# Moving four V projections between the first attention scores, exponentials by whole bank, and one pass for two softmaxes, in an eight-core HGRN2 and differential-attention step

## The chip, the cores and the metric

The kernel is one program on the 8 cores of one Trainium2 chip. Each core works on its own part of the prompt and on one sample sequence, and no core waits for another. The metric is the device time in microseconds (us) of the slowest core, as the median of several executions. Before the change it is 747.42 us (three executions, 744.88 to 748.72).

## What is computed

One decoder layer for a prompt of 2048 tokens with 16 meta tokens in front, and for eight sample tokens, each with a paged cache of 8192 keys and values:

```python
xn = rms_norm(h, norm_w[l]); proj = xn @ w_in[l]          # rq, rf, ri, rg | aq, ak, av, ag
o_rec = rms_norm(hgrn2_scan(rq, k_in, ri, log_f, S0)) * silu(rg)
s = einsum('bqhcd,bkhcd->bhcqk', q, k) * Dh ** -0.5       # c = 0, 1: two scores of a head
p = softmax(where(mask, s, -inf), axis=-1)
a = p[:, :, 0] - lam * p[:, :, 1]
o_att = rms_norm(a @ v, subln_w) * (1 - lam_init) * silu(ag)
y = rms_norm(h + concat([o_rec, o_att]) @ w_out, final_norm_w)
```

There are four recurrent heads and four attention heads; an attention head has two scores of width 64 and values of width 128. The new keys, values and states are outputs too.

## The kernel before, in words

**Layout.** A core owns 256 prompt tokens (with the sample token and the meta tokens, 273 columns, `OWN`). It recomputes the keys and values of up to 1792 earlier tokens, in 7 prefix blocks of 256 (`NBLK`, `BLK`); a core with fewer earlier tokens computes the same blocks on filler, whose sums are given the weight 0 (`core[:, C_BLOCK:]`) and whose values are scaled to 0 (`vscale`). Projections are made in float16 with split operands, three products each, so a round of `project` has 24 matmuls of 512 columns for V, or 48 of 256 columns for K.

**Order.** Every engine's order is written out by hand, with semaphores between the engines. The kernel has these stages: norms and the own projections; the first pass over the 7 blocks (forget gates and inputs of the recurrence); the second pass over the 7 blocks; eight attention tiles; the output projection.

**The second pass.** TensorE does for each block g `round_("K", g, 0)`, `level(2g)`, `round_("K", g, 1)`, `level(2g+1)`, `round_("V", g, 0)`, `round_("V", g, 1)` (L388 within `project`). `level` (L484) is the recurrence's own part. ScalarE evicts the high halves of K (L860) and all of V (L889), VectorE the low halves of K (L1271, `low_keys`). In block 5 the recurrence's outputs (`own_outputs`, L502 to L505) and state (`own_state`, L513) come in. `own_outputs(0)` waits for the semaphore `oq`, which VectorE raises after the tiles of block 4 (L1526, L1527). `own_outputs(1)` waits for `o_ev`, which VectorE raises after the tiles of block 5 (L1531). In block 6 come `recurrence_norms` (L563), which wait for ScalarE's square (L1047), and `own_state_sum` (L522).

**The paged cache.** GpSimd gathers tiles of 128 partitions by 1024 elements (512 KB) into a ring of four (`RING`, L1648). VectorE reduces one tile at a time: two instructions for keys (L1306, L1307), eight for values (L1320). `K_STEPS` and `V_STEPS` say how many tiles are reduced after `low_keys` of each block. After the last one VectorE updates the state (L1540) and adds up the sample's output (L1545).

**Attention.** The eight tiles (`STEPS`: head h, half t of the own tokens) have two scores each, so n runs from 0 to 15. In step n:

- TensorE makes `scores(n)` in four banks and 16 meta columns of a fifth (L672, L673, mask L695), each bank after ScalarE has read the one of step n-1 (`p_bank`, `p_meta`). Then it multiplies values of an earlier step (`values`, L726), at n = 9 and 13 it sums squares for a head's norm (`head_norm`, L733), and it transposes probabilities (`turns`, L703). At n = 1 it also makes the sample's output (`d_out`, L548, L549), after VectorE's L1545.
- VectorE takes the negated maximum over the banks in pieces (`maximum`, L1555 to L1562), and ends with the semaphore `m_done`.
- ScalarE waits for `m_done` and makes the exponentials (`weights`): one instruction for the 16 meta columns (L1069), seven for blocks of 256 (L1072), one for the own columns (L1077), each with its sum. Then it copies transposed probabilities (L1097), and at some n it splits an output weight (L809). GpSimd and VectorE make the low halves of those weights (L1672, L1673, L1169).
- VectorE then does half of an earlier tile's `difference`: four small instructions for the two sums (L1570 to L1573, with the first half only), one pass that scales the second softmax (L1576) and one that scales the first and adds them (L1577).

The probabilities lie in three buffers in turn, `Pw[s % 3]`: the normed inputs' buffer `xb`, the cache ring, and the slot of the V weights. At n = 2 ScalarE therefore waits for `d_acc` (the ring is free).

Near the start VectorE does a row of small set-up instructions (L1344 to L1356), after which it signals `lam_in`; ScalarE waits for it (L965) before it splits the second weight (L814).

## Time and profile before

| what | value |
|---|---|
| median of three executions | 747.42 us (744.88 to 748.72) |
| the profiled execution's own time | 749.18 us |
| its span, first to last instruction, slowest core (6) | 747.4 us |
| spans of the eight cores | 731.3 to 747.4 us |
| TensorE busy | 622.1 us (83%) |
| VectorE busy | 505.5 us (68%) |
| ScalarE busy | 300.1 us (40%) |
| GpSimd busy | 95.1 us (13%) |
| mean granted TensorE clock | 0.915 of 2.4 GHz |

The profile is of one execution. It lists for every engine when an instruction started and how long it took, what an engine waited for, and the chain of work that ended last. The granted clock is a share of full speed: 1 is 2.4 GHz and 0.5 is 1.2 GHz. Busy times of matmuls are modelled, and one matmul overlaps the next, so the distance from one start to the next is the better price. A matmul in float32 stands as two records.

### The profile page before, as it was taken

What the parts mean: (1) busy time and instruction counts of PE and PEld (TensorE: products, weight loads), DVE (VectorE), ACT (ScalarE), POOL (GpSimd) and SP (SyncE); (2) the same over time, 40 slices, a digit from 0 to 9 for tenths busy, and PEclk for the clock granted to TensorE, in tenths of its full rate; (3) what the DMA queues carried; (4) which work ended last, traced back from release to release, by engine and by line L of the source; (5) the groups of instructions that cost most, each with busy time, mean ns of one, the idle gap of its engine ahead of it and who ended that gap; (6) DMA issues with size and microseconds to landing.
All of it is one profiled execution on the core that took longest, in us unless ns stands there. A gap on an engine that the chain in (4) does not pass through costs nothing.

```text
span 747.4 us, 9535 instructions; the slowest of 8 cores (731.3 to 747.4 us)
## 1 busy us (share of the span) xinstructions
PE 622.1 (83%) x3689; PEld 396.1 (53%) x3689; DVE 505.5 (68%) x870; ACT 300.1 (40%) x654; POOL 95.1 (13%) x78
## 2 busy tenths in 40 slices
PE   0429697799989989988786599899979889898896
PEld 0328343247537545454464557666756336656685
DVE  3534529995996699853587576887856388978623
ACT  4354122845663665342011001102103558887532
POOL 0200000110111011100124010322320012322000
PEclk9978898899999999999999689999989658999998
DMA  4573711444385253341145122625540300211101
GB/s 132 180 242 114 221 75 56 135 162 155 97 255 176 79 169 112 142 161 67 41 130 196 30 75 96 225 88 186 208 141 0 113 0 29 61 40 57 57 2 56
DMA packets 21935, 85.22 MB, mean 114 GB/s; under 512 B 2545, under 2 KB 4209, under 8 KB 19074
## 3 DMA queue, kind: packets, MB, share of 16 engines
q1 hardware_dynamic: 12674, 51.05, 21.4%
q0 software_dynamic: 9216, 33.56, 13.6%
q8 instruction: 29, 0.48, 0.3%
q14 instruction: 16, 0.13, 0.1%
HBM read 73.52 MB, written 11.09 MB: 113 GB/s over the span
## 4 chain that ended last, share of the span: by engine, by line
PE 48%; DVE 28%; ACT 10%; issue 7%; DMA 7%; DVEq 0%; ACTq 0%
PE PS L388 30%; DMA wst<-wall 3%; PE PS L754 3%; DVE W_all L1172 3%; DVE xo_all L1320 3%; ACT region L821 3%; PE PS L726 2%; DVE ring L1306 2%; PE PS L484 2%; PE PS L673 2%; PE PS L672 2%; DVE dsm L1555 2%; DMA ring<-kcache,pg 1%; ACT W_all L814 1%; DVE ssum L1184 1%
## 5 line engine op out<-in xcount | busy, mean ns | idle before, releaser
L388 PE MATMUL PS<-W_all,xb 128*128 128x512 f16 x1008 | 229.8, 386 | 0.0
L388 PEld LDWEIGHTS PS<-W_all,xb 128*128 128x128 f16 x1008 | 100.7, 100 | 120.3 <-issue 9.8
L1648 POOL DMA_INDIRECT ring<-kcache,pg x32 | 36.1, 1129 | 363.0 <-DVE sc L1307 332.5
L388 PE MATMUL PS<-xo_all,W_all 128*128 128x257 f16 (+1 forms) x576 | 70.5, 286 | 12.1 <-DVE xo_all L1343 12.1
L388 PE MATMUL PS<-xb,W_all 128*128 128x256 f16 x672 | 78.4, 279 | 0.0
L388 PEld LDWEIGHTS PS<-xb,W_all 128*128 128x128 f16 x672 | 67.3, 100 | 10.2
L388 PEld LDWEIGHTS PS<-xo_all,W_all 128*128 128x128 f16 x576 | 58.4, 102 | 24.8 <-DVE xo_all L1343 12.9
L1320 DVE SCALAR_TENSOR_TENSOR xo_all<-ring,sc,xo_all 128x128 f32<-128x128 f32 x248 | 67.9, 346 | 5.2 <-DMA ring<-vcache,pg 2.4
L1172 DVE SCALAR_TENSOR_TENSOR W_all<-wst,small,W_all 128x512 f16<-128x512 f32 x64 | 44.8, 746 | 31.8 <-ACT W_all L814 31.8
L860 ACT ACTIVATE region<-PS 64x512 f16<-64x512 f32 (+1 forms) x36 | 19.7, 549 | 86.6 <-PE PS L388 86.4
L814 ACT ACTIVATE W_all<-wst,small 128x512 f16<-128x512 f32 x64 | 41.7, 707 | 30.5 <-DMA wst<-wall 30.4
L1648 POOL DMA_INDIRECT ring<-vcache,pg x32 | 34.7, 1085 | 116.0 <-DVE xo_all L1320 79.9
L672 PE MATMUL PS<-region,Q 128*128 128x512 f16 (+3 forms) x104 | 35.4, 341 | 11.6 <-ACT ring L1072 2.0
L889 ACT ACTIVATE region<-PS,small 128x512 f32<-128x512 f32 x14 | 9.6, 687 | 88.1 <-PE PS L388 88.1
L388 PE MATMUL PS<-W_all,xo_all 128*128 128x512 f16 (+1 forms) x144 | 35.0, 406 | 10.8 <-DVE region L1199 7.3
L1306 DVE TENSOR_TENSOR ring<-ring,qbc 128x1024 f32<-128x1024 f32 x32 | 39.0, 1218 | 4.3 <-DMA ring<-kcache,pg 4.2
L726 PE MATMUL PS<-xo_all,region 128*128 128x128 f32 (+1 forms) x264 | 38.4, 302 | 2.9 <-ACT xo_all L1097 2.9
L1271 DVE SCALAR_TENSOR_TENSOR region<-PS,region 64x512 f16<-64x512 f32 (+1 forms) x36 | 22.9, 635 | 25.3 <-ACT region L860 24.6
L1307 DVE TENSOR_REDUCE sc<-ring 128x16 f32<-128x1024 f32 x32 | 39.0, 1220 | 1.1
L726 PEld LDWEIGHTS PS<-xo_all,region 128*128 128x128 f32 (+1 forms) x264 | 35.3, 212 | 4.6 <-ACT xo_all L1097 3.2
L673 PE MATMUL PS<-region,QL 64*128 64x512 f16 (+3 forms) x104 | 35.2, 338 | 0.0
L417 PE MATMUL PS<-ssum,ones 128*128 128x256 f32 (+1 forms) x16 | 6.7, 506 | 34.2 <-DVE ssum L1184 34.2
(254 smaller groups left out, 902.7 us busy)
## 6 DMA issues: line engine op xcount, KB each, us to landing
wst<-wall SPq DMA_DIRECT2D x40, 512.0 KB, 4.4
region<-xg SPq DMA_DIRECT2D x7, 1024.0 KB, 7.2
x_halves_scratch<-xb SPq DMA_DIRECT2D x7, 1024.0 KB, 9.1
xb<-x_halves_scratch SPq DMA_DIRECT2D x7, 1024.0 KB, 8.9
region<-xg_own SPq DMA_DIRECT2D x1, 1092.0 KB, 8.2
gate_scratch<-region SPq DMA_DIRECT2D x2, 514.0 KB, 7.8
region<-xg_own SPq DMA_DIRECT2D x1, 1028.0 KB, 5.6
yT<-region SPq DMA_DIRECT2D x2, 514.0 KB
```

The costliest lines, as they stand in the source:

```text
L388: mm = pe.matmul(out, lhsT, rhs, start=(k == 0), stop=(k == 3 * DC - 1), skip_group_check=True)
L672: pe.matmul(out, Q2[:, hh, qs], K2[:, hh, first:first + w], start=start, stop=False, skip_group_check=True)
L673: return pe.matmul(out, QL[rows, h, qs], K2[rows, hh, first:first + w], start=False, stop=True, skip_group_check=True)
L726: mm = pe.matmul(PS[:, 7, 0:P], V[0:rows, v, h * P:(h + 1) * P], at[0:rows], start=(i == 0 and u == 0), stop=(i == 4))
L754: mm = pe.matmul(PS[:, OBANK[b], 0:NQ], x[:, c, ws], y[:, c, :], start=(c == 0 and y is yh and x is wh), stop=(c == DC - 1 and x is wl), s ...
L814: e = act.activation(hi[:, c, :], wst[:, n % 2, c, :], ACT.Copy, scale=nww[:, 2 * q + c:2 * q + c + 1])
L1172: e = ve.scalar_tensor_tensor(out=lo[:, c, :], in0=wst[:, n % 2, c, :], scalar=nww[:, 2 * q + c:2 * q + c + 1], in1=hi[:, c, :], op0=ALU.m ...
L1271: e = ve.scalar_tensor_tensor(out=keys(to, g, j, c), in0=half(PS[:, n % BANKS, :], rows, g), scalar=UNX, in1=keys(rows, g, j, c), op0=ALU. ...
L1306: link(ve.tensor_tensor(t, t, qbc[:, :].unsqueeze(1).to_broadcast([P, 2, G]), ALU.mult))
L1307: ve.tensor_reduce(sc[:, 2 * j:2 * j + 2, :].rearrange("p a c -> p (a c)"), tile_of(j).rearrange("p (a d) -> p a d", d=64), X, ALU.add).th ...
L1320: e = ve.scalar_tensor_tensor(out=vacc[:, xs_], in0=tile_of(j)[:, xs_], scalar=w, in1=vacc[:, xs_], op0=ALU.mult, op1=ALU.add)
L1648: pool.indirect_dma_start(out=tile_of(j), out_offset=None, in_=src, in_offset=bass.IndirectOffsetOnAxis(ap=pg[:, u:u + 1], axis=0)).then_i ...
```

## The change

The V projections of blocks 5 and 6 leave the second pass. They become four `late_values(k)`, one after each of `scores(0)` to `scores(3)`, into banks 5 and 6. VectorE evicts them (`keep_late`) after `maximum(1)`, `maximum(2)` and `maximum(3)`. In block 5 `own_outputs(0)` and `own_state` now stand ahead of `round_("K", 5, 1)`; in block 6 `recurrence_norms(0)` stands ahead of `round_("K", 6, 1)`, and so does the square on ScalarE. Two tiles of cached values go from block 5 to block 1. The buffers of probabilities change places, and a fourth is used for the first tile.

The exponentials are taken by bank: one for the meta columns, three of 512, and one of 384 or 512. The own columns now lie ahead of the meta columns. Block weights are replaced by five bank weights `bankw`, made by seven linked small instructions near the start. (Filler in a half-filled bank is a repeat of the meta tokens, and the fifth weight takes it off again.)

The combination is `p1 + (nlam * sum1 / sum2) * p2`, in one pass without the division by `sum1`. The head's norm takes that scale out again, if its epsilon is multiplied by `sum1` squared: this is `eps2`, spread to columns by a second matmul in `head_norm`.

```diff
-    ROUNDS += [("K", _g, 0), ("K", _g, 1), ("V", _g, 0), ("V", _g, 1)]
+    ROUNDS += [("K", _g, 0), ("K", _g, 1)]
+    if _g < NBLK - 2:
+        ROUNDS += [("V", _g, 0), ("V", _g, 1)]
-V_STEPS = {("2", 1): 4, ("2", 2): 6, ("2", 3): 6, ("2", 4): 6, ("2", 5): 6, ("2", 6): 4}
+V_STEPS = {("2", 1): 6, ("2", 2): 6, ("2", 3): 6, ("2", 4): 6, ("2", 5): 4, ("2", 6): 4}
...
-        Pw = [xb[:, :].bitcast(F32), ring[:, :], W_all[:, 4 * DC * G:].bitcast(F32)]
+        Pw = [ring[:, :], xb[:, :].bitcast(F32), W_all[:, 4 * DC * G:].bitcast(F32), W_all[:, 2 * DC * G - 64:4 * DC * G].bitcast(F32)]
+        def probs(s):
+            return Pw[(s - 1) % 3] if s else Pw[3]
...
-                round_("K", g, 1)
-                if g == MAXIMUM_AT + 1:
-                    d_sums()
-                if g < 4:
-                    level(2 * g + 1)
-                round_("V", g, 0)
                 if g == 5:
                     own_outputs(0)
                     own_state(0)
                     own_state(1)
                 if g == 6:
                     recurrence_norms(0)
-                round_("V", g, 1)
+                round_("K", g, 1)
+                if g == MAXIMUM_AT + 1:
+                    d_sums()
+                if g < 4:
+                    level(2 * g + 1)
+                if g < NBLK - 2:
+                    round_("V", g, 0)
+                    round_("V", g, 1)
...
+            def late_values(k):
+                g, j = LATE[k]
+                if k >= 2:
+                    pe.wait_ge(vl_ev, k - 1)
+                project(PS[:, 5 + k % 2, :], "V", slice(0, G), halves(g), slice(P * j, P * j + P), True).then_inc(vl_full, 1)
             def turn(s, i):
+                if s == 0 and i < 2:
+                    pe.wait_ge(vl_ev, 3 + i)
...
-                pe.matmul(PS[:, 4, P:P + NQ], ones[:, :], ssum[:, 0:NQ], start=True, stop=True).then_inc(e_ss, 1)
+                pe.wait_ge(eps_made, h + 1)
+                pe.matmul(PS[:, 4, P:P + NQ], ones[:, :], ssum[:, 0:NQ], start=True, stop=False, skip_group_check=True)
+                pe.matmul(PS[:, 4, P:P + NQ], ones[:, :], epsd[:, h % 2, :], start=False, stop=True, skip_group_check=True).then_inc(e_ss, 1)
...
-                for k in range(NBLK):
-                    e = act.activation(dst[:, BLK * k:BLK * k + BLK], PS[:, k // 2, BLK * (k % 2):BLK * (k % 2) + BLK], ACT.Exp,
-                                       bias=b, scale=0.125, accum_out=sums[:, c, k:k + 1])
-                    if k % 2:
-                        e.then_inc(p_bank, 1)
+                for k in range(4):
+                    v = G if k < 3 else BLK + w
+                    act.activation(dst[:, G * k:G * k + v], PS[:, k, 0:v], ACT.Exp, bias=b, scale=0.125,
+                                   accum_out=sums[:, c, k:k + 1]).then_inc(p_bank, 1)
...
+            link(ve.tensor_tensor(small[:, 56:60], there[:, :, 0], there[:, :, 1], ALU.subtract))
+            link(ve.tensor_copy(bankw[:, 0:3], there[:, 0:3, 0]))
...
+            link(ve.tensor_scalar(bankw[:, 4:5], small[:, 56:57], -float(BLK // META), 1.0, ALU.mult, ALU.add))
...
-                link(ve.tensor_scalar_mul(p2, p2, arw[:, 1:2]))
-                ve.scalar_tensor_tensor(out=p1, in0=p1, scalar=arw[:, 0:1], in1=p2, op0=ALU.mult, op1=ALU.add).then_inc(a_done, 1)
+                ve.scalar_tensor_tensor(out=p1, in0=p2, scalar=arw[:, 0:1], in1=p1, op0=ALU.mult, op1=ALU.add).then_inc(a_done, 1)
+                if part == 0:
+                    ve.tensor_scalar(eps2[:, t:t + 1], asl[:, 0:1], asl[:, 0:1], EPS, ALU.mult, ALU.mult).then_inc(e2_made, 1)
...
+                for k in ((), (0,), (1,), (2, 3))[n] if n < 4 else ():
+                    keep_late(k)
+                if n % 4 == 0 and n:
+                    output_eps(n // 4 - 1)
```

ScalarE's waits change with it: for n = 4 and n = 6 it waits until all four late projections are made, since their inputs and weights lie in the buffers that it then fills.

## Rows read from the trace of the kernel before

**Rows 1.** Spans and mean granted clock of the cores

```profile
core 6: 747.4 us, clock 0.915
```

**Rows 2.** Windows of core 6: length, busy (instructions) by engine, clock, DMA share, GB/s

```profile
582.60:609.90 27.30, 22.97 (x75) 10.47 (x75) 15.56 (x33) 12.49 (x58) 0.00 (x0) 0.51 0.14 47
609.90:620.10 10.20, 9.82 (x38) 6.17 (x36) 7.94 (x14) 8.41 (x37) 2.35 (x1) 0.50 0.00 0
620.10:701.60 81.50, 71.97 (x434) 46.41 (x432) 68.65 (x123) 64.84 (x239) 21.74 (x9) 0.98 0.18 56
```

**Rows 3.** Chain of waits near the start: start us, us, what

```profile
30.30 0.17 DVE small L1356
30.49 0.20 ACT small L965
...
30.79 1.23 ACT W_all L814 x2
```

**Rows 4.** Timeline of VectorE, second pass: start, us, line, shapes, [idle before]

```profile
452.51 1.40 DVE L1271 SCALAR_TENSOR_TENSOR region<-PS,region 64x512 f16<-64x512 f32 x2 [5.05 <-ACT region L860]
...
478.76 2.19 DVE L1320 SCALAR_TENSOR_TENSOR xo_all<-ring,sc,xo_all 128x128 f32<-128x128 f32 x8 [2.41 <-DMA ring<-vcache,pg]
```

**Rows 5.** Timeline of TensorE, blocks 5 and 6

```profile
522.02 10.64 PE L388 MATMUL PS<-xb,W_all 128*128 128x256 f16 x96
...
537.68 0.59 PE L502 MATMUL PS<-W_all,S_ 128*128 128x256 f32 x2
...
540.75 5.34 PE L388 MATMUL PS<-W_all,xb 128*128 128x512 f16 x24
...
549.89 1.19 PE L502 MATMUL PS<-W_all,S_ 128*128 128x256 f32 x2 [3.79 <-DVE RQ L1531]
...
554.29 11.35 PE L388 MATMUL PS<-xb,W_all 128*128 128x256 f16 x96
```

**Rows 6.** Timeline of VectorE, blocks 5 and 6

```profile
529.23 1.22 DVE L1527 TENSOR_TENSOR W_all<-kO,W_all 128x1024 f32<-128x1024 f32 x1
...
533.93 1.39 DVE L1271 SCALAR_TENSOR_TENSOR region<-PS,region 64x512 f16<-64x512 f32 x2 [2.06 <-ACT region L860]
...
568.34 9.07 DVE L1320 SCALAR_TENSOR_TENSOR xo_all<-ring,sc,xo_all 128x128 f32<-128x128 f32 x32
```

**Rows 7.** Timeline of ScalarE, the square of block 6

```profile
566.90 1.06 ACT L1047 ACTIVATE W_all<-RQ 128x1028 f32<-128x1028 f32 x1
```

**Rows 8.** Timeline of ScalarE, first exponential of step 0

```profile
585.71 0.27 ACT L1069 ACTIVATE xb<-PS,dsm 128x16 f32<-128x16 f32 x1 [4.84 <-DVE dsm L1562]
```

**Rows 9.** Timeline of TensorE, attention steps 1 to 4

```profile
591.48 0.58 PE L548 MATMUL PS<-ones,xo_all 128*128 128x1 f32 x2
...
595.58 0.20 PE L672 MATMUL PS<-region,Q 128*128 128x16 f16 x1
...
609.85 0.22 PE L672 MATMUL PS<-region,Q 128*128 128x16 f16 x1
```

**Rows 10.** Groups by form, 400 to 747 us: busy us, mean ns, idle before

```profile
L1072 ACT ACTIVATE xb<-PS,dsm 128x256 f32<-128x256 f32 x42 | 19.2, 487 | 0.0
...
L1097 ACT ACTIVATE xo_all<-PS 128x512 f32<-128x512 f32 x28 | 16.0, 635 | 6.5 <-PE PS L703 6.5
...
L733 PE MATMUL PS<-ssum,ones 128*128 128x257 f32 x8 | 2.6, 412 | 1.2 <-ACT ring L1069 0.7 <-ACT xb L1069 0.4
...
L1577 DVE SCALAR_TENSOR_TENSOR xb<-xb,dsm 128x912 f32<-128x912 f32 x2 | 2.3, 1169 | 0.1
...
L1576 DVE TENSOR_SCALAR xb<-xb,dsm 128x1024 f32<-128x1024 f32 x3 | 2.3, 778 | 0.1
```

**Rows 11.** Timeline of VectorE, attention steps 6 to 11

```profile
624.88 1.51 DVE L1576 TENSOR_SCALAR ring<-ring,dsm 128x1040 f32<-128x1040 f32 x1
...
666.96 1.96 DVE L1577 SCALAR_TENSOR_TENSOR ring<-ring,dsm 128x912 f32<-128x912 f32 x1
```

**Rows 12.** Timeline of TensorE, after the last score

```profile
701.62 3.00 PE L726 MATMUL PS<-xo_all,region 128*128 128x128 f32 x16 [2.94 <-ACT xo_all L1097]
```

More of the change, by code:

```diff
@@ L77 @@
 ROUNDS += [("K", "own", h) for h in range(H)] + [("V", "own", t) for t in range(3)]
+LATE = [(_g, _j) for _g in (NBLK - 2, NBLK - 1) for _j in range(2)]
 for _g in range(NBLK):
-    ROUNDS += [("K", _g, 0), ("K", _g, 1), ("V", _g, 0), ("V", _g, 1)]
+    ROUNDS += [("K", _g, 0), ("K", _g, 1)]
+    if _g < NBLK - 2:
+        ROUNDS += [("V", _g, 0), ("V", _g, 1)]
 RND = {k: n for n, k in enumerate(ROUNDS)}
@@ L128, in key_tiles @@
 def key_tiles(t):
-    return [(P * n, P, n) for n in range(PRE // P)] + [(PRE + META + P * u, P, 15 + u) for u in range(t + 1)] + [(PRE, META, 14)]
+    return [(P * n, P, n) for n in range(PRE // P)] + [(PRE + P * u, P, 15 + u) for u in range(t + 1)] + [(PRE + P * (t + 1), META, 14)]
 UNITS = 5
@@ L185, in build @@
         lbt = small[:, 24:28]
+        vscale = small[:, 40:48]
         W_all = sb("W_all", [P, 3 * 2 * DC * G + 64], F16)
@@ L254, in build @@
         sqR, rsR, gtR = (s0w[:, n * NY:(n + 1) * NY] for n in range(3))
-        Pw = [xb[:, :].bitcast(F32), ring[:, :], W_all[:, 4 * DC * G:].bitcast(F32)]
+        Pw = [ring[:, :], xb[:, :].bitcast(F32), W_all[:, 4 * DC * G:].bitcast(F32), W_all[:, 2 * DC * G - 64:4 * DC * G].bitcast(F32)]
         AT = xof[:, DC * OWN - 2 * G:].rearrange("p (b n) -> p b n", b=2)
         ATM = xof[0:META, DC * OWN - 2 * G - P:DC * OWN - 2 * G]
-        sums2 = dsm[:, 100:136].rearrange("p (s c b) -> p s c b", s=2, c=2)
+        sums2 = dsm[:, 100:120].rearrange("p (s c b) -> p s c b", s=2, c=2)
+        bankw = small[:, 48:53]
+        eps2 = dsm[:, 186:188]
+        epsd = cst[:, C_MASK:C_MASK + 2 * NQ].rearrange("p (b t) -> p b t", b=2)
         asm = dsm[:, 136:154]
@@ L702, in turn @@
                 for u, (c0, rows, _) in enumerate(unit_tiles(STEPS[s][1], i)):
-                    mm = pe.transpose(PS[0:rows, 5 + i % 2 if i < 4 else 5, u * P:(u + 1) * P], Pw[s % 3][:, c0:c0 + rows], ident)
+                    mm = pe.transpose(PS[0:rows, 5 + i % 2 if i < 4 else 5, u * P:(u + 1) * P], probs(s)[:, c0:c0 + rows], ident)
                 mm.then_inc(at_full, 1)
@@ L765, in _ @@
                     d_out()
+                if n < len(LATE):
+                    late_values(n)
                 if n >= 4:
@@ L889, in evict @@
                 act.activation(dst, src, ACT.Copy, scale=scale).then_inc(free_act, 1)
-            vscale = small[:, 40:48]
             def split_queries():
@@ L1047, in _ @@
                     act.activation(sqR, OH, ACT.Square).then_inc(r_sq, 1)
+                evict("K", g, 1)
                 for j in range(2):
-                    evict("V", g, j)
+                    if g < NBLK - 2:
+                        evict("V", g, j)
                     if g == 6:
@@ L1061, in weights @@
                     act.wait_ge(d_acc, 1)
+                if n in (4, 6):
+                    act.wait_ge(vl_full, len(LATE))
                 if c == 0 and s >= 3:
@@ L1115, in head_scales @@
                             act.wait_ge(w_lo_pool, WTILES)
-                        link(act.activation(RS[h], PS[:, 4, P:P + NQ], ACT.Ln, bias=epsc, scale=1.0 / P))
+                        link(act.activation(RS[h], PS[:, 4, P:P + NQ], ACT.Ln, scale=1.0 / P))
                 for h in heads:
@@ L1596, in mean @@
                     ve.wait_ge(ss_st, 16)
-                ve.tensor_scalar(RS[h], PS[:, 4, P:P + NQ], 1.0 / P, EPS, ALU.mult, ALU.add).then_inc(e_ms, 1)
+                ve.tensor_scalar(RS[h], PS[:, 4, P:P + NQ], 1.0 / P, None, ALU.mult).then_inc(e_ms, 1)
             def low_y(h):
```

44 lines of the change are left out of this document (29 added, 15 removed).

## The prediction

> **What bounds the kernel now.** I read the spans of the cores first. Core 6 ends last, at 747.4 us [rows 1], and all numbers below are from its trace. Then the windows of the late stages [rows 2]. The reader should see three things there. From 582.6 to 609.9, which is attention steps 0 to 3, TensorE runs at a mean clock of 0.51, so at the lower of its two levels, 1.2 GHz, although the matmuls fill 23.0 of 27.3 us. Step 4 (609.9 to 620.1) is the same and takes 10.2 us. From 620.1 to 701.6, the eleven steps 5 to 15 with the wait at their end, the clock is nearly full (0.98) and the three engines stand close together: TensorE 72.0, VectorE 68.7 and ScalarE 64.8 of 81.5 us. So no engine alone bounds attention. Each step goes round a ring: scores, maximum, exponentials, and the banks free again for the next scores.
>
> Then I read the timelines of blocks 5 and 6, because four V rounds leave there. TensorE is not simply full. It waited 3.79 us for VectorE ahead of `own_outputs(1)` and went on at half clock [rows 5], and VectorE ended the stage with four tiles of 2.27 us each (9.07 us from 568.34) [rows 6]. The first exponential starts at 585.71 and had waited for VectorE's maximum [rows 8]. So what ends this stage is VectorE's tiles, which stand behind `low_keys`, which stand behind the K rounds. The V rounds are cover for TensorE and lie on that path only where they stand ahead of a K round.
>
> **Part 1, set-up.** Seven linked small VectorE instructions are added between the constants and `lam_in`. The chain of waits runs through exactly this place: a small VectorE instruction at 30.30 hands over to ScalarE at 30.49, and the weight split follows at 30.79 [rows 3]. One small linked instruction therefore costs about 0.2 us (30.30 to 30.49, the nearest rows), and seven cost 1.4. VectorE idles right behind, but that is no cover, since it idles for ScalarE, which waits for `lam_in`. Ends: 0 (a later transfer hides it) to 1.6. I take **+1.4**. The first gathers start as much later, but their tiles are not used before the first pass.
>
> **Part 2, two tiles to block 1.** VectorE does 2 x 2.27 = 4.5 us more ahead of `low_keys` of block 2, where it had waited 5.05 us for ScalarE [rows 4]. That idle time covers it if the tiles have landed. In block 2 the sixth tile of a burst came 2.41 us late [rows 4], and the new fifth and sixth of block 1 can be as late. Ends: -0.3 and +2.4, I take **+0.4**. GpSimd's queue only follows the ring.
>
> **Part 3, blocks 5 and 6, to the first exponential.** The path in full, with today's clock times:
> - `oq` comes when L1527 ends, at 530.45 [rows 6]. K(5,0) ends at about 527.3 (half of the 96 matmuls) [rows 5], so TensorE now waits 3.2 us, where today K(5,1) and a V round cover this.
> - `own_outputs(0)` and `own_state`: 3.07 us at full clock (537.68 to 540.75) [rows 5]. The 3.79 us wait today was followed by half clock, where `own_outputs(1)` alone took 4.40 (549.89 to 554.29) [rows 5]. Between 3.1 and 6.1, I take 4.3: 534.8.
> - K(5,1), 5.3: 540.1. From the end of a K(5,1) round to the start of the tiles today: 532.5 to 535.3, which is ScalarE's eviction and `low_keys` (1.39 from 533.93) [rows 5, 6]: 2.9, so 543.0. VectorE idles some 8 us here.
> - Four tiles 9.1: 552.1. Copy, wait and `own_outputs(1)` at half clock, as today from 549.05 to 554.29: 5.3, so 557.4. TensorE stood still for about 12 us, from 540 to 553, with nothing left to cover it.
> - K(6,0) 5.3 and 0.8 for the half clock at its start (96 matmuls took 11.35 instead of 10.64) [rows 5]: 563.5. Now `recurrence_norms(0)` waits for the eviction of K(6,0) and the square, 1.06 us [rows 7]: 2.4 and 0.9 for the norms: 566.8.
> - K(6,1) 5.3, then 2.9, then four tiles 9.1: 584.1. From there to the first exponential today takes 8.3 us (577.4 to 585.71) [rows 6, 8], of which I count 3.4 as waits for TensorE's norms and first scores, done by then: 4.9, and 0.7 for half clock somewhere on the way: 589.7.
>
> Today it is 585.71 [rows 8]. So although 20.7 us of matmuls have left TensorE (24 matmuls in 5.2 us, four times), the first exponential starts **+4.0** later. Ends: -0.5 (full clock throughout) to +7.
>
> **Part 4, steps 0 to 3.** Today from the first exponential to the scores of step 4 takes 24.1 us (585.71 to 609.85) [rows 8, 9]. After: `scores(1)` 4.9 from the first exponential, paced by ScalarE; `d_out` 2.8 (today at half clock 4.1, 591.48 to 595.58 [rows 9], at full clock half of it, and I take a value between); a late round 5.2: 12.9. Then `scores(2)`, late, `scores(3)`, late: a score at full clock is 3.3 (an estimate: 5.4 at half clock today, of which the weight loads do not scale), so 2 x (3.3 + 5.2) = 17.0. Then the eviction of the last late round and the turns, 1.4. Sum 31.3, so **+7.2**. Only `late_values(0)` is hidden, since TensorE there waits for the first maximum. The others are in line: each score comes later than ScalarE could have taken it. VectorE's four evictions of 0.7 us lie in its idle time.
>
> **Part 5, step 4 at full clock.** The dense late rounds bring the clock back before step 4. That step took 10.2 us at half clock, a step at full clock takes 72.0 / 11.3 = 6.4 of TensorE's time [rows 2]: **-3.9**.
>
> **Part 6, steps 5 to 15.** ScalarE: eight exponentials of 256 go as four of 512. A 256 one repeats every 0.45 us (487 ns, overlapping the next, and its sum read). A copy of 512 is 635 ns [rows 10] and repeats, with a sum read, every 0.67. So 3.95 becomes 2.95, 1.0 us less in each step. Bounds: 512 columns cannot be under 0.6 nor above 2 x 0.45 = 0.9. VectorE: the scaling pass of 0.78 us goes [rows 10], against 0.1 to 0.2 us for `eps2` and the spread: 0.6 less. Neither is the bound afterwards. TensorE needs its 72.0 us, plus one more matmul pair for each of two head norms (0.41 us a record [rows 10], so about 0.5 each): 73.0. Today 9.5 us are lost above its busy time. I leave 2.8: the wait after the last score, which was 2.94 and of which two turned copies and the exponentials stay [rows 12], less half of what else is left. 75.8 against 81.5: **-5.7**. Ends: 0 (the ring stays tied elsewhere) and -9 (no wait left).
>
> A second thing in these rows is that VectorE was at times held: the 1040-element scaling took 1.51 us, while 1024 elements take 0.78, and a combination of 912 elements took 1.96, not 1.17 [rows 10, 11]. In both cases GpSimd was at work on output weights. I leave these holds in the sum as part of TensorE's remaining waits. The Trainium skill (SBUF — State Buffer, Who interferes with whom) says that VectorE and GpSimd contend for one shared port pair when VectorE runs in a two-port mode, as `tensor_scalar` can, and also when it has two inputs in SBUF while GpSimd reads. By that rule the hold does not leave with the scaling pass, as the combination that stays has two such inputs, and the rows show it held too. If both kinds were gone, part 6 would gain some 1 us more.
>
> **Part 7, tail.** Two more head norms with a second matmul pair, about **+0.7**. The output projection is untouched.
>
> **Sum.** 1.4 + 0.4 + 4.0 + 7.2 - 3.9 - 5.7 + 0.7 = +4.1 us, so a span of 751.5 for 747.4. The profiled execution itself took 749.18 us, 1.8 above the median of 747.42 (0.2%), with those 1.8 outside the span. I put the difference on the median: **751.5 us**. About 0.5% (3.7 us) is what a measurement of this kernel can tell from no change.
>
> **Rivals.**
> - *The late rounds fit into the holes (faster).* TensorE is idle or at half clock for most of 582 to 620. If the first exponential starts where it did (part 3 at 0) and the full clock holds from step 1 on, part 4 is TensorE's own work: three scores of 3.3, three late rounds of 5.2, `d_out` 2.1 and the turns 1.4 are 29.0, so +4.9. The sum is 1.4 + 0.4 + 0 + 4.9 - 3.9 - 5.7 + 0.7 = -2.2, and with part 6 at its end of -9 it is -5.5: 742 to 745. For it speaks the 0.51 clock [rows 2]. Against it: VectorE's tiles, behind `low_keys`, wait for a K round that now stands behind `oq`. It decides if the first exponential starts before 586. Chance 0.14.
> - *The gain of the shorter steps and the loss ahead of them cancel (no difference).* Parts 3 and 4 come to +7 together instead of +11.2, because the holes in block 5 cost less clock than I take, and the rest is as above: 747.4 + 1.8 + 7.0 - 3.9 - 5.7 + 0.7 = 747.3. Chance 0.24.
> - *The idle time costs more clock (slower still).* After the 12 us hole, the wait for the norms and the wait after `late_values(0)`, TensorE may run at 1.2 GHz through most of blocks 5, 6 and step 1. Then `own_outputs(0)` costs 6.1, `d_out` 4.1 and one K and one late round 3 us more each: +9 on parts 3 and 4, 757 to 760. For it: a 3.79 us hole was enough today [rows 5]. The Trainium skill (TensorE: Matmul & The Clock Gate, A second HAM failure mode: psum-queue depth-cycling) says that small idle gaps while matmul groups cycle through PSUM banks make the clock go back and forth; by that rule steps 5 to 15, which cycle through banks, would lose the full clock as well. The trace shows 0.98 there, with gaps, so I leave it out of the forecast. Chance 0.22.
> - *The gathered tiles are late in block 1.* Part 2 at +2.4 moves the whole to 753.5; it is inside the range.
>
> **How the numbers follow.** The forecast, 748 to 755, has 0.40, and 0.14 of this lies below 751.2. Faster by over 0.5% (below 743.7): the first rival, 0.14. Within 0.5%: the second, 0.24, and the lower part of the forecast, 0.14, so 0.38. Slower: the upper part of the forecast, 0.26, and the third, 0.22, so 0.48. The range of 743.5 to 759 leaves out about one tenth on each side: the better end of part 6 under the first rival, and the worse ends of parts 3 and 2 together under the third.
>
> **What would show it.** In the changed profile: the first L1069 at about 589 to 591 plus 1.8; a hole of about 12 us in TensorE's timeline ahead of the second `own_outputs`, with half clock behind it; the scores of step 4 about 12 us later than today; eleven steps in about 76 us, with ScalarE near 54 us busy there; L965 at about 31.9. If the hole is missing or shorter than 6 us, part 3 is wrong. If ScalarE still ends each step, part 6 is wrong. If step 5 starts with the clock at half, part 5 is wrong.

## The result, and the profile after

The changed kernel took 764.65 us (median of four executions, 759.85 to 769.26); the kernel before took 746.74 us beside it. The ratio is 1.0239, with a 95% interval of 1.0173 to 1.0305, so the change made the kernel slower. The forecast was 751.5 and the range ended at 759.0. The profile is of the execution that took 766.66 us. In the other three the slowest core belonged to a pair of neighbouring cores, or to two, with a mean clock of 0.893 to 0.904 against 0.927 to 0.939 on the rest, a slower state that some executions of other kernels here show too, the one before among them. In three later measurements of the same kernel (below) 24 of 26 executions took 749.95 to 758.55 us and two took 771.74 and 793.29. There the ratio was 1.0066, 1.0053 and 1.0078.

The spans of the cores in the profiled execution are the first thing to read, as they were before [rows 1]:

```profile
core 0: 744.3 us, clock 0.930
core 1: 748.5 us, clock 0.926
core 2: 741.3 us, clock 0.930
core 3: 744.4 us, clock 0.928
core 4: 740.8 us, clock 0.930
core 5: 744.8 us, clock 0.928
core 6: 759.1 us, clock 0.922
core 7: 764.9 us, clock 0.925
```

Six cores end between 740.8 and 748.5, against 732.0 to 742.7 for the same six before. Cores 6 and 7 end 10.6 and 16.4 us after the longest of them, with a mean clock that is hardly lower. Where they lose this is seen in TensorE's timeline of core 7, at the end of the round K(2,0):

```profile
444.53 3.98 PE L399 MATMUL PS<-xb,W_all 128*128 128x256 f16 x35
449.48 0.49 PE L399 MATMUL PS<-xb,W_all 128*128 128x256 f16 x3 [0.96 <-issue]
452.00 0.56 PE L399 MATMUL PS<-xb,W_all 128*128 128x256 f16 x2 [2.04 <-issue]
453.27 0.37 PE L399 MATMUL PS<-xb,W_all 128*128 128x256 f16 x1 [0.72 <-issue]
454.52 1.68 PE L399 MATMUL PS<-xb,W_all 128*128 128x256 f16 x7 [0.88 <-issue]
```

In the middle of one round, where no instruction waits for a semaphore, TensorE stands still and starts again, with starts 1.25 or 2.5 us apart. "issue" says that the profile shows nothing it waited for. The same happens near 482, 513 and 540 us, and on core 6 at almost the same places of the program (two of them within `level` there), and on no other core. Counted along TensorE's matmul records, the four stops begin at 2016, 2201, 2377 and 2518 on core 7 and at 2020, 2206, 2382 and 2519 on core 6, so at most 5 records apart. In time from each core's start they lie 4.5, 4.3, 2.6 and 2.5 us apart. So they follow the place in the program rather than a moment. The trace also holds the transfers that bring instructions: between 430 and 560 us they took 0.31 to 1.42 us on core 7 and 0.31 to 1.63 on core 0, so none of them was slow. TensorE's waits put down to issue add up to 17.6 us on core 7 between 420 and 550. From `low_keys(1,0)` to `low_keys(5,0)` the two cores take 124.6 and 123.7 us, the other six 100.9 to 106.0; before, cores 6 and 7 took 104.8 and 100.7.

**The change without the gaps.** The third measurement shows it on core 6, the core of the prediction, which is again the last one:

```profile
core 6: 751.6 us, clock 0.922
```

That is 4.2 us more than the 747.4 [rows 1]. TensorE's timeline of blocks 5 and 6, with ScalarE's first exponential and TensorE's first late round (the lines that answer to [rows 5, 8]):

```profile
522.44 5.40 PE L399 MATMUL PS<-xb,W_all 128*128 128x256 f16 x48
530.91 0.70 PE L513 MATMUL PS<-W_all,S_ 128*128 128x256 f32 x2 [3.07 <-DVE W_all L1559]
...
535.75 5.40 PE L399 MATMUL PS<-xb,W_all 128*128 128x256 f16 x48
553.78 1.19 PE L513 MATMUL PS<-W_all,S_ 128*128 128x256 f32 x2 [12.63 <-DVE RQ L1563]
554.76 0.64 PE L514 MATMUL PS<-W_all,iO 128*128 128x128 f32 x2
...
566.60 2.08 PE L574 MATMUL PS<-W_all,ones 128*128 128x257 f32 x4 [2.37 <-ACT W_all L1069]
...
584.90 7.96 PE L399 MATMUL PS<-W_all,xb 128*128 128x512 f16 x24
```

```profile
591.01 0.27 ACT L1096 ACTIVATE W_all<-PS,dsm 128x16 f32<-128x16 f32 x1 [10.93 <-DVE dsm L1594]
...
591.28 0.68 ACT L1100 ACTIVATE W_all<-PS,dsm 128x512 f32<-128x512 f32 x1
...
591.94 0.68 ACT L1100 ACTIVATE W_all<-PS,dsm 128x512 f32<-128x512 f32 x1
```

TensorE waits 3.07 us for `oq`, then 12.63 us for VectorE's copy of the first outputs, and runs at half clock behind it (0.64 us for a pair of L514, where the first pair took 0.38). Then it waits 2.37 for the square. The first late round takes 7.96 us, not 5.34, at a mean clock of 0.66. An exponential of 512 columns is 0.68 us long and repeats every 0.66.

VectorE in the same stretch (answers to [rows 6]):

```profile
542.42 1.39 DVE L1294 SCALAR_TENSOR_TENSOR region<-PS,region 64x512 f16<-64x512 f32 x2 [10.14 <-ACT region L885]
543.85 9.06 DVE L1343 SCALAR_TENSOR_TENSOR xo_all<-ring,sc,xo_all 128x128 f32<-128x128 f32 x32
552.94 0.69 DVE L1563 COPY RQ<-PS 128x512 f32<-128x512 f32 x1
```

VectorE idles 10.14 us for the eviction of K(5,1), works off four tiles, and only then makes the copy for which TensorE has stood still since 541.

The windows from the first exponential to the scores of step 4, of step 4, and from step 5 to the wait after the last score (answers to [rows 2], whose first window began 3.1 us ahead of the first exponential; columns as there):

```profile
591.00:624.95 33.95, 33.54 (x149) 15.97 (x147) 15.71 (x31) 12.56 (x41) 0.00 (x0) 0.90 0.07 25
624.95:630.55 5.60, 5.60 (x39) 3.70 (x36) 4.33 (x12) 1.44 (x5) 2.35 (x1) 1.00 0.01 1
630.55:704.90 74.35, 69.66 (x439) 45.59 (x436) 61.85 (x125) 56.67 (x159) 22.64 (x9) 1.00 0.20 61
```

In the first window TensorE is full (33.54 of 33.95 us), so the late rounds are in line, and the clock is 0.90 instead of 0.51. Step 4 takes 5.60 us instead of 10.20. The eleven steps behind take 74.35 instead of 81.50.

### The profile page after: what moved, and what is told of

The parts are those of the page before. It is cut to its first block, busy times and chain, and to the rows that moved or that the text cites. A ratio compares the mean times of both kernels' runs of the same rounds, so it can differ in the third digit from the quotient of the medians.

```text
span 764.9 us, 9431 instructions; the slowest of 8 cores (740.8 to 764.9 us)
## 1 busy us (share of the span) xinstructions
PE 619.9 (81%) x3697; PEld 395.8 (52%) x3697; DVE 498.3 (65%) x882; ACT 282.0 (37%) x522; POOL 95.9 (13%) x78
## 4 chain that ended last, share of the span: by engine, by line
PE 52%; DVE 25%; issue 10%; ACT 7%; DMA 6%; DVEq 0%; SPq 0%; ACTq 0%
PE PS L399 32%; PE PS L777 3%; PE PS L495 3%; PE PS L747 3%; DVE W_all L1195 3%; DVE ring L1329 3%; PE PS L685 2%; ACT region L846 2%; PE PS L684 2%; DMA region<-xg 2%; DVE xb L1215 2%; PE PS L724 1%; DMA wst<-wall 1%; DMA ring<-kcache,pg 1%; ACT xb L866 1%
## 5 line engine op out<-in xcount | busy, mean ns | idle before, releaser
L399 PEld LDWEIGHTS PS<-W_all,xb 128*128 128x128 f16 x1008 | 100.9, 100 | 121.7 <-issue 12.0
L399 PE MATMUL PS<-xb,W_all 128*128 128x256 f16 x672 | 83.6, 284 | 17.6 <-issue 17.6
L399 PEld LDWEIGHTS PS<-xb,W_all 128*128 128x128 f16 x672 | 67.9, 102 | 27.2 <-issue 16.2
L1343 DVE SCALAR_TENSOR_TENSOR xo_all<-ring,sc,xo_all 128x128 f32<-128x128 f32 x248 | 67.9, 346 | 8.1 <-issue 5.4
L399 PEld LDWEIGHTS PS<-xo_all,W_all 128*128 128x128 f16 x576 | 57.8, 101 | 24.0 <-DVE xo_all L1366 12.7
L1195 DVE SCALAR_TENSOR_TENSOR W_all<-wst,small,W_all 128x512 f16<-128x512 f32 x64 | 44.8, 746 | 30.9 <-ACT W_all L839 30.9
L747 PE MATMUL PS<-xo_all,region 128*128 128x128 f32 (+1 forms) x264 | 34.3, 280 | 2.1 <-ACT xo_all L1120 2.1
L1587 DVE TENSOR_REDUCE dsm<-PS 128x1 f32<-128x1024 f32 x16 | 19.5, 1221 | 22.8 <-PE PS L685 22.0
L846 ACT ACTIVATE region<-region 128x2048 f32<-128x2048 f32 (+1 forms) x8 | 31.5, 3942 | 7.5 <-DMA region<-xg_own 6.6
L684 PE MATMUL PS<-region,Q 128*128 128x512 f16 (+3 forms) x104 | 32.0, 308 | 1.9 <-ACT W_all L851 1.5
L747 PEld LDWEIGHTS PS<-xo_all,region 128*128 128x128 f32 (+1 forms) x264 | 31.3, 191 | 3.8 <-ACT xo_all L1120 2.4
```

What stands on the lines that cost most here:

```text
L399: mm = pe.matmul(out, lhsT, rhs, start=(k == 0), stop=(k == 3 * DC - 1), skip_group_check=True)
L684: pe.matmul(out, Q2[:, hh, qs], K2[:, hh, first:first + w], start=start, stop=False, skip_group_check=True)
L747: mm = pe.matmul(PS[:, 7, 0:P], V[0:rows, v, h * P:(h + 1) * P], at[0:rows], start=(i == 0 and u == 0), stop=(i == 4))
L846: act.activation(squares_of(n).rearrange("p t c -> p c t"), stage(n), ACT.Square).then_inc(sq_done, 1)
L1195: e = ve.scalar_tensor_tensor(out=lo[:, c, :], in0=wst[:, n % 2, c, :], scalar=nww[:, 2 * q + c:2 * q + c + 1], in1=hi[:, c, :], op0=ALU.m ...
L1343: e = ve.scalar_tensor_tensor(out=vacc[:, xs_], in0=tile_of(j)[:, xs_], scalar=w, in1=vacc[:, xs_], op0=ALU.mult, op1=ALU.add)
```

## Experiments

Every kernel ran beside the kernel before on the same chip: e1 to e4 on one chip, e5 to e8 on a second, e9 to e12 on a third, e13 to e15 on a fourth. The time of the kernel before was 748.41, 751.64, 748.16 and 750.17 us there. So kernels of different chips are compared by their ratios or by a stage, and blocks 1 to 4 took 1 to 4 us more on the second chip, whatever the kernel. The table has, for the profiled execution of each, the mean over the eight cores of four stages, in us: from `low_keys(1,0)` to `low_keys(5,0)` (blocks 1 to 4), on to the first exponential (blocks 5, 6), on to the first exponential of step 5 (steps 0 to 4), and on to that of step 15 (steps 5 to 14).

```
kernel                     blocks 1-4  blocks 5,6  steps 0-4  steps 5-14
before                          102.8        54.9       38.6        71.0
changed, 1st                    108.1        58.2       43.3        66.0
changed, 2nd (e5)               106.3        56.7       42.5        66.0
changed, 3rd (e11)              102.6        58.7       43.5        66.0
changed, 4th (e13)              102.5        58.3       43.5        66.0
e1  no late rounds              103.0        55.0       37.3        66.0
e7  e1, banks only              106.7        55.7       37.9        69.5
e8  e1, one pass only           104.2        54.6       38.5        69.4
e2  late rounds only            103.2        57.7       46.1        72.9
e3  gathers back                102.9        62.2       42.2        66.0
e14 e3 again                    102.6        62.1       42.1        66.0
e4  order back                  103.2        46.0       42.7        66.0
e9  e1, tiles moved             102.7        48.4       37.5        66.0
e6  two late                    106.1        46.1       40.9        66.0
e12 e6, set-up late             102.6        44.8       42.4        66.0
e10 one late                    102.6        44.8       36.0        66.0
e15 e10, set-up late            103.1        44.8       36.3        66.0
```

**e1: everything but the late rounds.**

```
 for _g in range(NBLK):
-    ROUNDS += [("K", _g, 0), ("K", _g, 1)]
-    if _g < NBLK - 2:
-        ROUNDS += [("V", _g, 0), ("V", _g, 1)]
+    ROUNDS += [("K", _g, 0), ("K", _g, 1), ("V", _g, 0), ("V", _g, 1)]
...
-V_STEPS = {("2", 1): 6, ... ("2", 5): 4, ("2", 6): 4}
+V_STEPS = {("2", 1): 4, ... ("2", 5): 6, ("2", 6): 4}
```

> The changed kernel with the four V rounds, the order of own_outputs and norms, and the gathered tiles as before; whole-bank exponentials and the one-pass combination stay. Theory (the late rounds cost, the rest gains; TensorE's stalls on cores 6 and 7 belong to the moved gathers): set-up +1, blocks 5 and 6 and steps 0 to 4 near 0, steps 5 to 15 -5 to -6, so 741 to 744 us, and no pair of cores over 10 us longer than the others. Rival (the stalls come with something else in the change, or from the chip): one pair of cores still 12 to 25 us longer, 755 or more.

742.98 us against 748.41, ratio 0.9899 (0.9816 to 0.9982). As the theory said: nothing moves ahead of step 0, and the steps 5 to 14 are 5.0 us shorter. So the cost of the change lies in what e1 takes back together: the late rounds, the order around them and the moved tiles.

**e2: the late rounds and the new order, with the old exponentials and combination.** The edit puts back the nine exponentials, L1576 and the norms, and drops the set-up.

> The changed kernel with exponentials of 256 and the two-pass combination as before; the late V rounds, the new order in blocks 5 and 6 and the moved gathers stay, the seven set-up instructions are gone. Theory: on cores without stalls +3.3 to the first exponential, +6 to +8 to step 4, nothing gained after step 5, so about +9 on before (755), and about 770 with the stalls of cores 6 and 7. Rival (whole-bank exponentials are what makes steps 0 to 4 late): under 750 without stalls.

762.27 us, ratio 1.0152 (1.0065 to 1.0239), so 13.9 us more, where 9 were expected. Blocks 5 and 6 lose 2.8 us and steps 0 to 4 7.5, about as expected, but what had been taken as unchanged loses 1.9 in steps 5 to 14 and 2.4 behind them. Why the old exponentials fare worse behind the late rounds than before was not tried.

**e3: the gathered tiles back in block 5.** Only `V_STEPS` as in e1.

> The changed kernel with four gathered tiles in block 1 and six in block 5, as before. Theory (moving two gathers forward makes their traffic meet TensorE's instruction or operand traffic, and cores 6 and 7 stall for that): no matmul gap inside a round on any core, all cores within 12 us of each other; the two tiles in block 5 make the wait ahead of the second own_outputs 17 us instead of 12.6, so 753 to 756. Rival (the stalls have another cause): gaps of 1 and 2 us inside rounds again on a pair of cores, 765 to 770.

754.32 us against 748.41, ratio 1.0076 (1.0045 to 1.0108), with no gap and no core beyond the rest. The wait ahead of the second `own_outputs` is what the sum predicts, 12.63 and two tiles:

```profile
560.01 1.19 PE L513 MATMUL PS<-W_all,S_ 128*128 128x256 f32 x2 [17.22 <-DVE RQ L1563]
```

The absent gaps seemed to speak for the gathers as their root. e5, e11 and e13 take this back.

**e4: the order as before, late rounds and all else as changed.**

```
-                if g == 5:
-                    own_outputs(0)
-                    own_state(0)
-                    own_state(1)
-                if g == 6:
-                    recurrence_norms(0)
                 round_("K", g, 1)
...
+                if g == 5:
+                    own_outputs(0)
+                    own_state(0)
+                    own_state(1)
+                if g == 6:
+                    recurrence_norms(0)
```

ScalarE's square moves back behind `evict("K", 6, 1)` in the same way.

> The changed kernel with own_outputs(0) and own_state behind K(5,1), recurrence_norms(0) behind K(6,1), and ScalarE's square behind the eviction of K(6,1), as before. Theory: low_keys(5,1) no longer waits for oq and own_outputs, so the wait of 12.6 us ahead of the second own_outputs shrinks by 6 to 8 and the first exponential comes 5 to 9 us earlier on every core: 756 to 760 if a pair stalls, 743 to 746 if none does. Rival (the path runs through VectorE's tiles alone and the order matters little): within 2 us of the changed kernel core by core.

743.33 us, ratio 0.9902 (0.9860 to 0.9944), faster than before. Blocks 5 and 6 take 46.0 instead of 58.7 us: the order alone costs 12.7, more than the 5 to 9 expected. TensorE's wait shrinks only from 12.63 to 9.56 us. So its wait was not the price. What the order back brings is that `low_keys(5,1)` comes 6.4 to 8.1 us earlier behind `low_keys(5,0)` on every core, and the last of VectorE's tiles 10.7 to 14.4 us earlier (each core against the same core of e11).

**e5, e11, e13: the changed kernel again**, unchanged, on three chips.

> The changed kernel once more, on this chip, for its spread. Theory (a pair of neighbouring cores loses 10 to 20 us in some executions of any of these kernels, and the change itself costs every core about 4): most runs 749 to 752, since e3 took 754.3 and its wait for two more tiles in block 5 is 4.4 longer; only runs in which a pair shows a clock under 0.91 or gaps inside rounds lie over 757. Rival (the change itself makes a pair stall): nearly all runs 759 to 770 again.

> The changed kernel, third measurement. Theory: 4 to 5 us over before on the same chip (ratio 1.005 to 1.007) and no gaps inside rounds, as in the second measurement; the gaps and the 15 to 20 us of one pair in the first are a disturbance of that execution. Rival (the changed kernel meets it more often than others do): a ratio of 1.01 or more again, with gaps of 1 and 2 us inside rounds on a pair of cores, while e9, e10 and e12 on the same chip show none.

> The changed kernel, fourth measurement. Theory (the stop-and-go of cores 6 and 7 in the first measurement is not the change's): ratio 1.005 to 1.007 and no gaps of over 0.5 us inside a round on any core. Rival (the change brings it, on some chips): gaps of 1 and 2 us inside rounds at the ends of K(2,0), K(3,0) and K(5,0) on a pair of cores, ratio over 1.015.

755.60 against 751.64, ratio 1.0066 (1.0040 to 1.0092); 753.19 against 748.16, 1.0053 (1.0034 to 1.0073); 754.56 against 750.17, 1.0078 (1.0050 to 1.0107). No matmul gap of over 0.3 us inside a round of the second pass on any core of the three profiles. The rivals, who expected 759 to 770 us or ratios of 1.01 and more, are out in all three. The numbers of the theories fit less well: e5 was to have most runs at 749 to 752 and had 752.8 to 758.6 (the kernel before took 751.64 on that chip), e11 is within its 1.005 to 1.007, and e13 lies a little above.

**e14: e3 once more, beside e13.**

> e3 again, beside the changed kernel on the same chip, to tell its price. Theory: the two gathered tiles that go back to block 5 cost 4.4 us in the wait ahead of the second own_outputs, less what the clock gives back; 1 to 5 us over the changed kernel, no gaps. Rival (if e13 shows gaps): e14 shows none, then the moved gathers are at their root; e14 shows them too, then they are not.

758.24 against 750.17, ratio 1.0090 (1.0050 to 1.0131). The ratio is within the interval of e13's 1.0078, so the whole can't be told from e13. In the table it loses 3.8 us in blocks 5 and 6 and gets 1.4 back in steps 0 to 4. Since e13 had no gaps, it says nothing of their root.

**e6: only block 6's V rounds late, old order.** `LATE` keeps `(6, 0)` and `(6, 1)`, and block 5 runs its V rounds where it did before.

> As e4, but only the two V rounds of block 6 are late; those of block 5 run where they ran before. Theory (late round 0 hides under the wait for the first maximum and the first exponential still comes 3.5 us earlier; the V rounds of block 5 were cover for VectorE's tiles): no gain ahead of K(6,0), -3.5 to the first exponential, steps 0 to 3 at -1 to +1, so 737 to 741. Rival (the V rounds of block 5 lie on the path, worth 6 us there): 743 to 746, slower than e4 by 3 or more.

743.22 us against 751.64, ratio 0.9898 (0.9864 to 0.9932), where 737 to 741 was expected. That is the rival's 743 to 746, but the rival also had it 3 us or more slower than e4, and the ratios are the same (0.9902 there). Blocks 5 and 6 are as short as in e4 though block 5 has its V rounds back. So the claim "no gain ahead of K(6,0)" fell: the gain there does not come from the V rounds. What e4 and e6 share ahead of K(6,0), against the kernel before, is `V_STEPS`.

**e9: e1 with the tiles moved.**

> e1 (no late rounds, old order) with six gathered tiles in block 1 and four in block 5, as in the change. Theory (the 6 us that e4 and e6 gained between K(5,1) and K(6,0) come from the two tiles that left block 5, not from late V rounds): that stage 5 to 6 us shorter than before, nothing lost in block 1, the first exponential 5 to 6 earlier, total 9 to 11 under before. Rival (the V rounds of block 5 are what made it long, or block 1 gives the time back): that stage within 2 us of before, or blocks 1 to 4 over 3 us longer.

735.34 us against 748.16, ratio 0.9828 (0.9806 to 0.9849), 12.8 us less where 9 to 11 were expected. Blocks 5 and 6 take 48.4 us, 6.5 less than before, and blocks 1 to 4 give nothing back. TensorE's timeline shows why (core 0):

```profile
533.77 5.34 PE L397 MATMUL PS<-W_all,xb 128*128 128x512 f16 x24
538.95 0.59 PE L511 MATMUL PS<-W_all,S_ 128*128 128x256 f32 x2
...
542.03 5.34 PE L397 MATMUL PS<-W_all,xb 128*128 128x512 f16 x24
547.21 0.59 PE L511 MATMUL PS<-W_all,S_ 128*128 128x256 f32 x2
...
549.41 10.64 PE L397 MATMUL PS<-xb,W_all 128*128 128x256 f16 x96
```

With two tiles fewer VectorE is ready in time, the 3.79 us wait of [rows 5] is gone, the first pair of the second `own_outputs` takes 0.59 where it took 1.19, and the K rounds of block 6 10.64 where they took 11.35. The V rounds of block 5 are the cover under which this happens.

**e10: e6 with only V(6,1) late.**

> As e6 with only V(6,1) late, run behind scores(0). Theory (late round 0 is hidden by the wait for the first maximum; late round 1 is not): half of the 3.5 us to the first exponential is kept, and steps 1 and 2 are 2 to 4 us shorter than in e6; total within 1 us of e6 or up to 2 less. Rival (both rounds are covered): 1 to 2 us slower than e6.

731.01 us against 748.16, ratio 0.9772 (0.9755 to 0.9789). The theory had the direction and much too little: 0 to 2 us less than e6 were expected. Blocks 5 and 6 lose nothing to e12 (44.8), and steps 0 to 4 are 4.9 us shorter than in e6, 6.4 shorter than in e12 (next), and 1.5 shorter than in e9, which has no late round. The one late round stands in the wait for the first maximum. In the 8 us ahead of the first exponential the mean clock was 1.00 on six cores, where e9 had 0.75 to 0.85; on cores 3 and 5 it was 0.79, and the round took 6.7 and 6.5 us. On core 4:

```profile
572.66 0.17 PE L685 MATMUL PS<-region,Q 128*128 128x16 f16 x1 [1.48 <-ACT W_all L852]
...
575.62 5.35 PE L400 MATMUL PS<-W_all,xb 128*128 128x512 f16 x24
580.81 0.17 PE L685 MATMUL PS<-region,Q 128*128 128x16 f16 x1
```

**e12 and e15: the set-up instructions behind the first maximum**, of e6 and of e10.

> As e6, with the seven set-up instructions moved from in front of lam_in to the wait behind the first maximum. Theory: ScalarE's start after lam_in comes about 1.4 us earlier, the first maximum and exponential lose nothing, and the whole is 1 to 1.5 us faster than e6. Rival (the start is hidden by later transfers): no difference from e6 in the time at block 1.

> e10 (one late V round, old order, tiles moved, whole-bank exponentials, one pass) with the set-up instructions behind the first maximum. Theory: lam_in 1.3 us earlier than in e10, nothing lost later, so 2.3 to 2.6% faster than before. Rival (the instructions cost the first steps as much): e10's ratio of 0.977.

e12 739.89 against 748.16, ratio 0.9822 (0.9786 to 0.9858); e15 730.08 against 750.17, ratio 0.9752 (0.9710 to 0.9793). In both `lam_in` is back where it was before. Whether e12 is the 1 to 1.5 us faster than e6 that it should be is not settled: the two ran on different chips, and the ratios are 0.8% apart. The instructions cost 0.3 us in steps 0 to 4 of e15. e15 is the fastest of the study, but its interval holds e10's ratio, so the gain of the moved set-up is not shown in the time.

**e7 and e8: the two halves of e1's gain.**

> e1 with the two-pass combination and its norms as before: of the change only whole-bank exponentials stay. Theory (steps 5 to 15 were held by ScalarE's nine exponentials in the ring): keeps more than half of the gain of e1, 742 to 745. Rival (VectorE's scaling pass was the longer leg): 747 to 749, as before.

> e1 with nine exponentials of 256 as before: only the one-pass combination stays, without the set-up instructions. Theory (ScalarE's leg stays as long): a gain of 1 to 3 us, 745 to 748. Rival (VectorE's leg was the longer one): nearly all of e1's gain, 742 to 744.

750.86 against 751.64, ratio 1.0002 (0.9976 to 1.0027), and 749.13, ratio 0.9990 (0.9966 to 1.0015). The theory of e7, more than half of e1's gain, fell. That of e8, a gain of 1 to 3 us, is neither shown nor refuted by its interval; its rival, nearly all of e1's gain, fell. Neither half alone gives a time that can be told from before, though together they gave 1.0%. The windows of core 6 from the first exponential of step 5 to that of step 15, in the order before, e7, e8, e1 (columns as in [rows 2]):

```profile
625.00:697.06 72.06, 65.45 (x396) 42.49 (x395) 63.30 (x112) 58.37 (x215) 21.54 (x9) 0.98 0.17 49
```

```profile
626.33:694.24 67.91, 63.61 (x400) 41.54 (x400) 61.86 (x112) 48.79 (x136) 22.06 (x9) 1.00 0.18 54
```

```profile
611.26:680.97 69.71, 65.44 (x395) 42.70 (x395) 56.64 (x111) 58.34 (x216) 21.85 (x9) 0.98 0.16 50
```

```profile
623.54:689.51 65.97, 63.36 (x401) 41.74 (x400) 55.54 (x111) 48.95 (x135) 22.43 (x9) 1.00 0.18 53
```

e7 takes 9.6 us from ScalarE and leaves VectorE at 61.86; e8 takes 6.7 from VectorE and leaves ScalarE. On this core each gives a part (4.2 and 2.4 us). In the mean of the cores it is 1.5 and 1.6 of 5.0: the ring goes on turning at the pace of the leg that is left. For e7 this mean is of two kinds: four cores took 67.9 us, one 69.4, and three 71.7 to 71.8, no less than before; why these three got nothing was not tried. With both gone, TensorE is the bound, 63.36 of 65.97, and the stage takes 66.0 us in every kernel of the table that has both.

## Why the prediction was wrong, step by step

The time was wrong, and the direction right. The step that failed is the sum itself as a forecast of the slowest core: it was built on core 6 with a term for each edit, and for blocks 1 to 4 it had only part 2, +0.4 us with +2.4 as its worse end. In the profiled execution cores 6 and 7 took 124.6 and 123.7 us there, 19.8 and 23.0 more than before, and 102.7 was the mean of the other six. No rival had such a term either: the slowest one ended at 760. In three further measurements of the same kernel the ratios were 1.0066, 1.0053 and 1.0078; the forecast's was 751.5 / 747.42, 1.0055. So the gaps are not a price that the change always pays. What starts them is open. So is what the other three executions of the first measurement lost to them: these have no trace, and their slowest cores also had the lower clock, for which the sum had no term.

By its own steps, against the third measurement (core 6, gaps absent):
- **Part 1, set-up, +1.4.** The time from the last memset ahead of it to `lam_in` grew from 0.76 to 2.06 us on every core, so +1.30; the timeline has the seven instructions from 29.14 on, 0.19 to 0.24 us apart, and `lam_in` at 31.23:

```profile
29.14 0.15 DVE L1375 TENSOR_TENSOR small<-core 128x4 f32<-128x4 f32 x1
...
30.24 0.15 DVE L1381 TENSOR_SCALAR small<-small 128x1 f32<-128x1 f32 x1
...
31.23 0.16 DVE L1388 TENSOR_TENSOR small<-par 128x4 f32<-128x4 f32 x1
```

- **Part 2, +0.4.** Blocks 1 to 4 took 102.6 us against 102.8 in the mean of the cores, so nothing; it was covered, also for the tiles' landing.
- **Part 3, +4.0.** On core 6 60.1 against 55.2 us, +4.9; in the mean +3.8. Its hole of "about 12 us" is the 12.63, the wait for `oq` 3.07 for 3.2, that for the square 2.37 for 2.4. The first exponential came at 591.01; the forecast, with parts 1 and 2, was 591.5. The path that was added up ran through the new order, K(5,1) behind `oq` and `own_outputs`, but the order was never priced by itself, and the hole without cover was not the price. e4 still has a hole of 9.56 us and is 12.7 us shorter in this stage. By the means of the table the parts are: the order +12.7 (e11 against e4), the moved tiles -6.5 (e9), the V rounds taken from block 6 -3.6 (e10 against e9) and those taken from block 5 +1.2 (e4 against e12), together the +3.8. The last one is the least sure, as e6, on another chip, took 46.1.
- **Part 4, +7.2.** Here it was +9.8 (24.14 to 33.94 us). The term that was mis-sized is the second late round: counted with 5.2 us, it took 7.64 to the next start, at a mean clock of 0.67. The clock had fallen during `d_out` (L559, L560) just ahead of it, whose matmuls have one column each. `d_out` itself took 3.20 for 2.8. The first late round was as long (7.79 to the next start), but it was not in the sum, and `scores(1)` behind it ended 4.64 us after the first exponential for the 4.9 counted. The third and the fourth took the 5.2. In the four profiles of the changed kernel the second late round took 6.5 to 8.2 us on every core. TensorE's timeline, and the windows of `d_out` and of this round (columns as in [rows 2]):

```profile
595.65 0.38 PE L559 MATMUL PS<-ones,xo_all 128*128 128x1 f32 x2
...
598.33 0.58 PE L560 MATMUL PS<-sc,region 17*128 17x1 f32 x2
598.85 7.81 PE L399 MATMUL PS<-W_all,xb 128*128 128x512 f16 x24
606.49 0.17 PE L684 MATMUL PS<-region,Q 128*128 128x16 f16 x1
...
609.78 5.35 PE L399 MATMUL PS<-W_all,xb 128*128 128x512 f16 x24
```

```profile
595.65:598.85 3.20, 3.20 (x18) 3.08 (x17) 1.60 (x4) 1.46 (x5) 0.00 (x0) 0.72 0.00 0
598.85:606.49 7.64, 7.64 (x25) 2.96 (x25) 0.82 (x2) 1.48 (x6) 0.00 (x0) 0.67 0.01 2
```

- **Part 5, -3.9.** -4.6: 10.23 to 5.60 us; the clock was back, as forecast.
- **Part 6, -5.7.** -7.1: 81.5 to 74.4 us. TensorE kept 4.7 us of waits in this stretch, as the window shows, for the 2.8 left, and its own work came to 69.7 for the 73.0 counted.
- **Part 7, +0.7.** +0.9.

The whole is +4.2 on this core for the +4.1 of the forecast, but with parts 3 and 4 at +14.7 for +11.2, and parts 5 and 6 at -11.7 for -9.6: errors of 3.5 and 2.1 us that cancel in part, and block 1 began only 0.8 us later, not 1.4. That the total agrees is luck to this extent. The first rival (late rounds fit the holes) is refuted by the full first window; the second lies outside all four intervals. Of the third, the half clock behind the hole and in one late round is there (2.4 us, where it counted 3), but not the full price through block 6: K(6,0) and K(6,1) took 6.05 and 6.02 us, for the 5.40 of K(5,0).

The rule on depth-cycling that stood beside the third rival (the Trainium skill, TensorE: Matmul & The Clock Gate, A second HAM failure mode: psum-queue depth-cycling) would have cost steps 5 to 15 the full clock. The granted clock there is 1.00, so it did not act here.

Part 6 left the holds of VectorE by GpSimd in the sum. Of four combinations that run beside GpSimd's scaling one is still held. Timeline of core 6, third measurement:

```profile
630.49 1.28 DVE L1608 SCALAR_TENSOR_TENSOR ring<-ring,dsm 128x1024 f32<-128x1024 f32 x1
...
635.20 2.78 POOL L1724 TENSOR_SCALAR wst<-wst 128x1024 f32<-128x1024 f32 x1 [7.17 <-ACT W_all L834]
635.29 2.04 DVE L1608 SCALAR_TENSOR_TENSOR ring<-ring,dsm 128x1040 f32<-128x1040 f32 x1
```

The combination that starts 0.1 us behind the start of GpSimd's scaling takes 2.04 us; others of 1040 elements take 1.29. The Trainium skill (SBUF — State Buffer, Who interferes with whom) says that a VectorE instruction with two inputs in SBUF contends with a GpSimd instruction that reads SBUF. The trace agrees for two of the four: here VectorE lost 0.75 us, and at 674.37 the scaling that starts 0.11 us behind a combination took 3.68 us instead of 2.77. The two combinations that start 0.80 and 0.93 us into a scaling of 2.77 us took 1.32 and 1.29 us, next to nothing more. So it counts how far the other instruction has come, and not only that the two overlap.

## What to carry to other kernels

Cover is worth what stands behind it: moving a producer (here the outputs that need `oq`) ahead of a round delays everything that the round feeds, even if the engine that issues it has room, so follow each moved wait to the slowest engine's queue. Work that fills a hole pays once and in the first hole only: one late round in the wait for the first maximum gained, the second to fourth stood in line, and the second, behind matmuls of one column, also ran at a clock of 0.67. Where two engines share a ring, shorten both legs before judging either, and where a result and a profile differ core by core, measure again before explaining the sum.

## What had not been expected of the hardware

- TensorE stood still inside rounds and `level`, on two neighbouring cores and in one profile only, with starts 1.25 or 2.5 us apart, at four places of the program that agree within 5 matmul records between the cores. VectorE went on with its tiles in the meantime. The same program showed none in three further profiles, nor did any other kernel of the study. No run tells the cause.
- The time from the first exponential of step 5 to that of step 15 was 65.9 to 66.0 us on all eight cores of thirteen profiles, once both legs were short; before, it was 70.5 to 72.1.
- Two tiles of VectorE's work (4.5 us) were worth 6.5 us where they stood ahead of a copy that TensorE needed. The wait that went was 3.79 us; behind it `own_outputs(1)` fell from 4.40 to 2.20 us and the K rounds of block 6 from 11.35 to 10.64, as the clock no longer dropped.
- A combination on VectorE and a scaling on GpSimd cost each other 0.75 to 0.91 us when one started about 0.1 us behind the other, and 0.03 us or less when VectorE started 0.8 us or more behind.
